# A band-attention stage: the softmax denominator from a ones block beside V

## The chip, the cores and the metric
The kernel runs on all 8 cores of one Trainium2 chip. Each core holds one batch element (4096 positions of width 1024) and the same weights; the cores do not talk to each other. The metric is the device time of the slowest core in microseconds. The median of three runs of the kernel before is 5129.18 us.

## The reference, cut to what matters
One layer of a streaming encoder: a feed-forward block, a mixer of three attention branches with gates, a second feed-forward block and a final norm. The change is in branch B, chunked band attention, 8 heads of width 64:

```python
def chunk_band_attention(q, k, v, rel_table):
    ...
    sc = jnp.einsum('bcqhd,bckhd->bchqk', qc, kb).astype(jnp.float32) * scale
    ...
    sc = sc + rel_table.astype(jnp.float32)[:, rel][None, None]
    valid = jnp.repeat(band_idx >= B_LEFT_CHUNKS, CHUNK, axis=1)
    sc = jnp.where(valid[None, :, None, None, :], sc, NEG)
    p = jax.nn.softmax(sc, axis=-1)
    o = jnp.einsum('bchqk,bckhd->bcqhd', p.astype(v.dtype), vb)
    return o.reshape(b, s, h * d)
```

A query sees its own chunk of 64 positions and the eight before it.

## The kernel before, in words
Activations are kept transposed, features on partitions and positions along the free dimension. A loop over eight tiles `t` of T = 512 positions does, for each: the first feed-forward block, the projections (`run_jobs`), branch A (differential attention over all earlier blocks, 4 heads), branch B, branch C (attention to 256 memory tokens, 4 heads), the gates and branch outputs, the output projection, and the second feed-forward block. Weights are streamed by SP's DMA queue from a bf16 copy in DRAM into a ring of four slots.

Each engine works through its own list in the order in which the program adds to it; a class `Sched` derives the semaphore waits from the ranges that operations read and write. A matmul is recorded at L435, an activation at L443 or L446, a two-operand VectorE operation at L450, a scalar-tensor-tensor at L457. No planner moves anything: a TensorE operation that waits holds all behind it.

Branch B works on head pairs `c` = 0 to 3 and, in each, on `half` = 0 and 1, so on eight heads in a tile. For each head it goes over the 128-position key blocks `j` of the band, eight in tiles 1 to 7 and four in tile 0. For a block: a score matmul of `bkT` with `bqT` (64 rows), an Exp on ScalarE into `etmp`, and a product with the exponentiated bias table `BT` on VectorE. The columns of the eight blocks are 128, 256, 384, 512, 512, 384, 256 and 128. Two blocks later come two matmuls with the same moving operand: the value matmul (`bvc`, 64 outputs) into bank `O`, and a ones-matmul (`cm`, 64 outputs) into bank `Ss`, which sums the weights. Both halves of a pair write to their own 64 partitions of the same two banks. At the start of a head the first three score matmuls come one behind the other, and at its end the last three blocks' value matmuls.

What follows a head, its tail, is a generator. Its first step runs at once; each further one when `tick()` is called, once a block, after the block's product. `b_tail` has three steps: Ln of `Ss`, Exp of minus that, product with `O` into `oT(1, c)`. The tail of branch A's heads, `a_tail`, is longer. Its row sums stand for two maps in the two halves of the partitions; it takes Ln and Exp, splits the result in a bf16 high and low part (cast and subtraction into `sqh`), and spreads each half over all partitions with matmuls by the selection matrices `CM_SEL0` and `CM_SEL1`. The tail of branch A's last head runs beside branch B's first two heads. `drain()` ends all tails before branch C.

Of the kernel before, what the change touches and what calls it, by code (L numbers as in the profile page):

```python
# [8 lines left out]
F32 = mybir.dt.float32  # L9
# [22 lines left out]
PV_LAM = 71  # L32
# [320 lines left out]
def build_program(S=SEQ, debug=False):  # L353
# [23 lines left out]
    bvc = sb("bvc", [128, 8, 512], BF16)  # L377
# [10 lines left out]
    pv = sb("pv", [128, NPV], F32)  # L388
# [136 lines left out]
    dma("sp", pv[:, :], pvec_d[:, :], "pvl", writes=[pv[:, :]])  # L525
# [7 lines left out]
    tt(lamt[:, 0:64], pv[:, PV_LAM:PV_LAM + 64], pv[:, PV_LAM + 64:PV_LAM + 128], ALU.mult)  # L533
    tt(lamt[:, 64:128], pv[:, PV_LAM + 128:PV_LAM + 192], pv[:, PV_LAM + 192:PV_LAM + 256], ALU.mult)
# [154 lines left out]
    for t in range(NT):  # L689
# [47 lines left out]
        def job_tm(slot, tb, dst):  # L737
            def gen():
# [4 lines left out]
                sc.add("act", lambda e: e.copy(out=dst, in_=p[:, :]), reads=[p[:, :]], writes=[dst])  # L743
# [44 lines left out]
        w = lazy_unit("in_bv", lambda sl, tb: job_tm(sl, tb, bvc[:, (t * 4 + tb) % 8, :]))  # L788
# [90 lines left out]
        for c in range(4):  # L879
            O = ps[(c % 2) * 2]  # L880
            Ss = ps[(c % 2) * 2 + 1]
            for half in range(2):
                hb = 2 * c + half
                rows = slice(half * 64, half * 64 + 64)
# [4 lines left out]
                for j in js + [None, None]:  # L889
# [14 lines left out]
                    if len(pend) > 2 or (j is None and pend):  # L904
                        pj, pc0, pc1, pE = pend.pop(0)
                        first = pj == jlo
                        last = pj == jhi
                        sk = pj % 8
                        mm(O[rows, pc0:pc1], bvc[:, sk, hb * 64:(hb + 1) * 64], pE[:, pc0:pc1],
                           start=first, stop=last, skip_group_check=True, tile_position=(0, half * 64))  # L910
                        mm(Ss[rows, pc0:pc1], C(CM_ONES, 64), pE[:, pc0:pc1],
                           start=first, stop=last, skip_group_check=True, tile_position=(0, half * 64))
                assert not pend

            def b_tail(c=c, O=O, Ss=Ss):
                r = f_next()
                act(r, Ss[:, :], AF.Ln)
                yield
                act(r, r, AF.Exp, scale=-1.0)
                yield  # L920
                tt(oT(1, c), O[:, :], r, ALU.mult)

            g = b_tail()
            next(g)
            tails.append(g)
# [113 lines left out]
```

How the kernel before makes its waits and increments, by code:

```python
        def run(engobj, e):  # L315
            for op in self.ops[e]:
                for (kind, key), val in op.waits:
                    if kind == "c":
                        s, v = rank[(key, val)]
                    else:
                        s, v = dsem[key], val
                    engobj.wait_ge(s, v)
                if op.fn is None:
                    continue
                inst = op.fn(engobj)
                if op.dma is not None:
                    inst.then_inc(dsem[op.dma[0]], 16)
                elif op.flag:
                    s, _ = rank[(e, op.pos)]
                    inst.then_inc(s, 1)
```

## Time and profile before

| | us |
|---|---|
| median of the runs (5126.15 to 5506.42) | 5129.18 |
| profiled execution, its own time | 5131.63 |
| its span, slowest core | 5130.1 |
| TensorE matmuls busy | 4424.0 (86%) |
| ScalarE busy | 2570.4 (50%) |
| VectorE busy | 1596.7 (31%) |
| mean granted TensorE clock, slowest core | 0.904 |

Busy shares are means over stages that differ. The granted clock is a share of 2.4 GHz: 1.00 is 2.4 GHz, 0.50 is 1.2 GHz. Matmuls overlap in the engine, so the duration of one (0.38 us for 512 columns at 1.00) is longer than the distance from one to the next (0.21 us); the start times of successive rows give the pace.

### The profile page before, as it was taken

To read this page: it belongs to the slowest core of one execution; us is meant where nothing else is said; L and a number is where in the kernel's file an instruction comes from. 1 tells how busy PE (TensorE), PEld (TensorE's weight loads), DVE (VectorE), ACT (ScalarE), POOL (GpSimd) and SP (SyncE) were. 2 spreads that over 40 slices of the span, in tenths; PEclk is the share of its full clock that TensorE was granted. 3 is DMA by queue.
4 is the path that set the end of the run, shared out by engine and by line. 5 is a ranking of instruction groups with operands and counts; after the bars stand their busy time and mean duration, and the time that the engine had idled before them with its cause. 6 is when DMAs were issued, how large, how long until landed. Compare 5 with 4: busy or idle time off the path is not lost.

```text
span 5130.1 us, 60919 instructions; the slowest of 8 cores (5114.1 to 5130.1 us)
## 1 busy us (share of the span) xinstructions
PE 4424.0 (86%) x19100; PEld 1785.2 (35%) x19100; DVE 1596.7 (31%) x2583; ACT 2570.4 (50%) x4503; POOL 106.8 (2%) x130
## 2 busy tenths in 40 slices
PE   1757677989898998998899898998989989899988
PEld 0323223424343343333343243433434324343333
DVE  0323323334333333324332243313433124331133
ACT  1315433466337643566347653476534855347653
POOL 0010000000000000000000000000000000000000
PEclk9877888989899898989899798998989979899889
DMA  9994996303441144203441044400443003430023
GB/s 151 173 158 75 155 167 171 122 6 132 156 136 34 66 141 155 95 1 116 155 142 43 5 144 156 134 19 13 150 155 127 13 1 140 156 132 29 1 99 119
DMA packets 98036, 531.36 MB, mean 104 GB/s; under 512 B 9280, under 2 KB 10432, under 8 KB 61248
## 3 DMA queue, kind: packets, MB, share of 16 engines
q1 hardware_dynamic: 88800, 471.54, 28.7%
q0 software_dynamic: 8928, 55.94, 9.0%
q8 instruction: 166, 2.72, 0.2%
q14 instruction: 142, 1.16, 0.1%
HBM read 566.60 MB, written 72.35 MB: 125 GB/s over the span
## 4 chain that ended last, share of the span: by engine, by line
PE 74%; DMA 11%; ACT 6%; DVE 4%; issue 4%; DVEq 0%; ACTq 0%; another core or an unknown queue 0%; POOL 0%; SPq 0%; POOLq 0%
PE psb L435 74%; DMA wring<-scr 7%; ACT ftmp L443 2%; DMA x_sb<-xT 2%; ACT ftmp L446 2%; ACT etmp L443 1%; DMA x_sb<-memT 1%; DVE U L457 1%; DVE ftmp L450 1%; DMA x_sb<-btab 1%; DVE etmp L450 1%; DVE qn L457 0%; ACT sqh L443 0%; ACT U L443 0%; DVE sqh L450 0%
## 5 line engine op out<-in xcount | busy, mean ns | idle before, releaser
L435 PE MATMUL psb<-hT,wring 128*128 128x512 bf16 (+1 forms) x8480 | 1980.0, 390 | 142.2 <-DVE hT L457 62.6
L435 PEld LDWEIGHTS psb<-hT,wring 128*128 128x128 bf16 x8480 | 841.1, 100 | 1248.7 <-issue 317.4
L443 ACT ACTIVATE etmp<-psb 128x512 bf16<-128x512 f32 (+3 forms) x1696 | 821.9, 530 | 405.0 <-PE psb L435 401.1
L435 PE MATMUL psb<-U,wring 128*128 128x512 bf16 x4096 | 939.3, 384 | 61.4 <-DMA wring<-scr 53.3
L443 ACT ACTIVATE ftmp<-psb 128x512 f32<-128x512 f32 x448 | 267.7, 597 | 678.6 <-PE psb L435 678.6
L435 PEld LDWEIGHTS psb<-U,wring 128*128 128x128 bf16 x4096 | 403.1, 99 | 558.1 <-issue 93.8
L443 ACT ACTIVATE U<-x_sb 128x512 bf16<-128x512 f32 (+1 forms) x226 | 141.2, 632 | 897.1 <-DVE x_sb L457 620.1
L435 PE MATMUL psb<-etmp,cm 128*128 128x512 bf16 (+7 forms) x1696 | 561.0, 391 | 0.0
L450 DVE TENSOR_TENSOR ftmp<-ftmp,psb 128x512 f32<-128x512 f32 x416 | 283.3, 687 | 799.3 <-ACT ftmp L443 775.0
L443 ACT ACTIVATE ftmp<-ftmp 128x512 f32<-128x512 f32 (+1 forms) x677 | 426.1, 630 | 55.4 <-ACT ftmp L446 0.8
L446 ACT ACTIVATE ftmp<-ftmp,sm 128x512 f32<-128x512 f32 x544 | 392.5, 722 | 51.3 <-ACT ftmp L443 1.1
L435 PE MATMUL psb<-etmp,avc 128*128 128x512 bf16 (+3 forms) x1152 | 334.8, 373 | 0.0
L435 PE MATMUL psb<-U,cm 128*128 128x512 bf16 (+1 forms) x264 | 104.5, 438 | 261.7 <-ACT U L443 261.6
L435 PE MATMUL psb<-U,akT 64*128 64x512 bf16 (+3 forms) x1152 | 259.6, 375 | 38.1 <-ACT etmp L443 23.0
L457 DVE SCALAR_TENSOR_TENSOR x_sb<-psb,x_sb 128x512 f32<-128x512 f32 x128 | 88.5, 692 | 574.4 <-PE psb L435 574.4
L450 DVE TENSOR_TENSOR U<-ftmp,psb 128x512 bf16<-128x512 f32 x352 | 241.9, 687 | 39.2 <-PE psb L435 3.2
L450 DVE TENSOR_TENSOR etmp<-etmp,BT 128x128 bf16<-128x128 bf16 (+1 forms) x480 | 153.9, 324 | 316.5 <-ACT etmp L443 310.6
L435 PE MATMUL psb<-etmp,bvc 128*64 128x128 bf16 (+1 forms) x480 | 210.8, 440 | 39.4 <-DVE etmp L450 39.0
L435 PEld LDWEIGHTS psb<-etmp,cm 128*128 128x128 bf16 (+1 forms) x1696 | 190.8, 113 | 132.1 <-issue 11.2
L450 DVE TENSOR_TENSOR ftmp<-etmp,psb 128x512 f32<-128x512 bf16 x192 | 132.1, 688 | 300.7 <-ACT etmp L443 257.5
L446 ACT ACTIVATE ftmp<-psb,smb 128x512 f32<-128x512 f32 x192 | 129.8, 676 | 112.6 <-PE psb L435 112.6
L837 DVE COPY ftmp<-psb 128x512 f32<-128x512 f32 x32 | 22.1, 690 | 502.1 <-PE psb L435 502.1
(62 smaller groups left out, 2210.3 us busy)
## 6 DMA issues: line engine op xcount, KB each, us to landing
wring<-scr SPq DMA_DIRECT2D x250, 1024.0 KB, 5.1
wring<-scr SPq DMA_DIRECT2D x128, 704.0 KB, 4.1
wring<-scr SPq DMA_DIRECT2D x96, 768.0 KB, 4.8
scr<-wall POOLq DMA_DIRECT2D x33, 1024.0 KB, 24.4
x_sb<-xT SPq DMA_DIRECT2D x16, 1024.0 KB, 7.9
outT<-U SPq DMA_DIRECT2D x8, 2048.0 KB, 13.8
scr<-wall POOLq DMA_DIRECT2D x16, 704.0 KB, 21.8
scr<-wall POOLq DMA_DIRECT2D x12, 768.0 KB, 24.6
```

Source lines behind the costliest of these rows:

```text
L435: sc.add("pe", lambda e: e.matmul(out, lhsT, rhs, start=start, stop=stop, **kw), reads=[lhsT, rhs], writes=[out])
L443: sc.add("act", lambda e: e.activation(out=out, in_=in_, func=func, scale=scale), reads=rd, writes=[out])
L446: sc.add("act", lambda e: e.activation(out=out, in_=in_, func=func, bias=bias, scale=scale), reads=rd, writes=[out])
L450: sc.add(eng, lambda e: e.tensor_tensor(out=out, in0=in0, in1=in1, op=op), reads=[in0, in1], writes=[out])
L457: sc.add(eng, lambda e: e.scalar_tensor_tensor(out=out, in0=in0, scalar=scalar, in1=in1, op0=op0, op1=op1), reads=rd, writes=[out])
L837: sc.add("dve", lambda e: e.tensor_copy(out=fb, in_=ps[1][:, :]), reads=[ps[1][:, :]], writes=[fb])
```

## The change
The value buffer `bvc` becomes 768 columns wide for each block: for each head pair 64 columns of the first head's values, 64 ones, and 64 of the second's. The weights of the value matmul are a window of 128 columns, values and ones, or ones and values, so one matmul gives a head's output on one half of the partitions and its denominator on the other. The ones-matmuls are gone. Each head has a bank `Ob` of its own and a tail of its own, in six steps: Ln, Exp, cast and subtraction, two selection matmuls that bring the reciprocal to the partitions of the output, a copy out of PSUM, and the product. The value projection's copy into `bvc` is done in two pieces. Three memsets at the start write the ones and clear `sqh` and `qn`, whose unused halves the selection matmuls read. To make room, the `a_lambda` parameters are loaded into a temporary.

```diff
-    bvc = sb("bvc", [128, 8, 512], BF16)
+    bvc = sb("bvc", [128, 8, 768], BF16)
...
+    memset(bvc[:, :, :].rearrange("p s (c w) -> p (s c) w", w=192)[:, :, 64:128], 1.0)
+    memset(sqh[:, :, :], 0.0)
+    memset(qn[:, :, :], 0.0)
...
-                sc.add("act", lambda e: e.copy(out=dst, in_=p[:, :]), reads=[p[:, :]], writes=[dst])
+                if isinstance(dst, tuple):
+                    bslot = bvc[:, dst[1], :].rearrange("p (c w) -> p c w", w=192)
+                    pin = p[:, :].rearrange("p (c h d) -> p c h d", c=4, h=2)
+                    for hh in range(2):
+                        o_ap = bslot[:, :, 128 * hh:128 * hh + 64]
+                        i_ap = pin[:, :, hh, :]
+                        sc.add("act", lambda e, o_ap=o_ap, i_ap=i_ap: e.copy(out=o_ap, in_=i_ap),
+                               reads=[p[:, :]], writes=[o_ap])
...
-            O = ps[(c % 2) * 2]
-            Ss = ps[(c % 2) * 2 + 1]
             for half in range(2):
                 hb = 2 * c + half
+                Ob = ps[(c % 2) * 2 + half]
...
-                        mm(O[rows, pc0:pc1], bvc[:, sk, hb * 64:(hb + 1) * 64], pE[:, pc0:pc1],
-                           start=first, stop=last, skip_group_check=True, tile_position=(0, half * 64))
-                        mm(Ss[rows, pc0:pc1], C(CM_ONES, 64), pE[:, pc0:pc1],
-                           start=first, stop=last, skip_group_check=True, tile_position=(0, half * 64))
+                        vaug = bvc[:, sk, c * 192 + 64 * half:c * 192 + 64 * half + 128]
+                        mm(Ob[:, pc0:pc1], vaug, pE[:, pc0:pc1],
+                           start=(pj == jlo), stop=(pj == jhi), skip_group_check=True)
...
-            def b_tail(c=c, O=O, Ss=Ss):
-                r = f_next()
-                act(r, Ss[:, :], AF.Ln)
-                yield
-                act(r, r, AF.Exp, scale=-1.0)
-                yield
-                tt(oT(1, c), O[:, :], r, ALU.mult)
+                def b_tail(c=c, half=half, Ob=Ob):
+                    orows = slice(half * 64, half * 64 + 64)
+                    srows = slice((1 - half) * 64, (1 - half) * 64 + 64)
+                    r = f_next()
+                    act(r[srows, :], Ob[srows, :], AF.Ln)
+                    yield
+                    act(r[srows, :], r[srows, :], AF.Exp, scale=-1.0)
+                    yield
+                    rhi = q_next()
+                    rlo = q_next()
+                    sc.add("dve", lambda e: e.tensor_copy(out=rhi[srows, :], in_=r[srows, :]),
+                           reads=[r[srows, :]], writes=[rhi[srows, :]])
+                    tt(rlo[srows, :], r[srows, :], rhi[srows, :], ALU.subtract)
+                    yield
+                    pbc = ps_next()
+                    sel = C(CM_SEL1 if half == 0 else CM_SEL0)
+                    mm(pbc[:, :], sel, rhi, start=True, stop=False)
+                    mm(pbc[:, :], sel, rlo, start=False, stop=True)
+                    yield
+                    sc.add("act", lambda e: e.copy(out=r[orows, :], in_=pbc[orows, :]),
+                           reads=[pbc[orows, :]], writes=[r[orows, :]])
+                    yield
+                    tt(oT(1, c)[orows, :], Ob[orows, :], r[orows, :], ALU.mult)
```

TensorE's list at the start of a head with a tail before it (tile 1, a head in the middle of branch B), before the change; `U,bkT` are score matmuls, `etmp,bvc` value matmuls, `etmp,cm` ones-matmuls:

```order
619 L435 MATMUL psb<-etmp,cm 64x128
620 L435 MATMUL psb<-U,bkT 128x128
621 L435 MATMUL psb<-U,bkT 128x256
622 L435 MATMUL psb<-U,bkT 128x384
623 L435 MATMUL psb<-etmp,bvc 64x128
624 L435 MATMUL psb<-etmp,cm 64x128
625 L435 MATMUL psb<-U,bkT 128x512
626 L435 MATMUL psb<-etmp,bvc 64x256
627 L435 MATMUL psb<-etmp,cm 64x256
```

The same place after the change; `qn,cm` are the two selection matmuls of the head before:

```order
590 L435 MATMUL psb<-etmp,bvc 128x128
591 L435 MATMUL psb<-U,bkT 128x128
592 L435 MATMUL psb<-U,bkT 128x256
593 L435 MATMUL psb<-U,bkT 128x384
594 L435 MATMUL psb<-qn,cm 128x512 x2
595 L435 MATMUL psb<-etmp,bvc 128x128
596 L435 MATMUL psb<-U,bkT 128x512
597 L435 MATMUL psb<-etmp,bvc 128x256
```

The selection matmuls stand between the third score matmul and the first value matmul of every head.

VectorE's list for one head after the change: `etmp,BT` are the bias products, the cast and the `qn` subtraction are new, and so is the half-height product into `U`:

```order
363 L450 TENSOR_TENSOR etmp<-etmp,BT 128x256
364 L935 CAST qn<-ftmp 64x512
365 L450 TENSOR_TENSOR qn<-ftmp,qn 64x512
366 L450 TENSOR_TENSOR etmp<-etmp,BT 128x384
367 L450 TENSOR_TENSOR etmp<-etmp,BT 128x512 x2
368 L450 TENSOR_TENSOR U<-psb,ftmp 64x512
369 L450 TENSOR_TENSOR etmp<-etmp,BT 128x384
370 L450 TENSOR_TENSOR etmp<-etmp,BT 128x256
```

The cast and the subtraction stand behind the second bias product, the product into `U` behind the fifth.

At the end of branch B the last tail is drained; TensorE's list there after the change, `U,mkT` being the first scores of branch C:

```order
656 L435 MATMUL psb<-etmp,bvc 128x384
657 L435 MATMUL psb<-etmp,bvc 128x256
658 L435 MATMUL psb<-etmp,bvc 128x128
659 L435 MATMUL psb<-qn,cm 128x512 x2
660 L435 MATMUL psb<-U,mkT 128x512 x2
```

Before, the scores of branch C followed the last ones-matmul directly.

## Rows read from the trace of the kernel before

**Rows 1.** The page's chain by line.
```profile
PE psb L435 74%; DMA wring<-scr 7%; ACT ftmp L443 2%; DMA x_sb<-xT 2%; ACT ftmp L446 2%; ACT etmp L443 1%; DMA x_sb<-memT 1%; DVE U L457 1%; DVE ftmp L450 1%; DMA x_sb<-btab 1%; DVE etmp L450 1%; DVE qn L457 0%; ACT sqh L443 0%; ACT U L443 0%; DVE sqh L450 0%
```

**Rows 2.** Stretches: length, busy (instructions) of PE, PEld, DVE, ACT, POOL, clock, DMA, GB/s.
```profile
1104.65:1113.16 8.51, 7.92 (x25) 2.48 (x25) 3.11 (x9) 4.32 (x10) 0.00 (x0) 0.50 0.00 0
1113.16:1118.76 5.60, 4.86 (x26) 1.74 (x25) 2.60 (x8) 3.28 (x8) 0.00 (x0) 1.00 0.00 0
495.31:510.81 15.50, 10.85 (x25) 2.73 (x25) 2.76 (x4) 8.80 (x16) 0.00 (x0) 0.50 0.01 2
3559.57:3571.97 12.40, 6.05 (x26) 1.80 (x25) 2.77 (x4) 8.80 (x16) 0.00 (x0) 1.00 0.00 1
```

**Rows 3.** Stretches: sums over seven tiles of half 0, halves 1-7, half 1; tile 0.
```profile
sum 93.23, PE 68.82 PEld 20.14 DVE 41.94 ACT 41.65 POOL 0.00; mean PE 9.83 PEld 2.88 DVE 5.99 ACT 5.95 POOL 0.00
...
sum 385.74, PE 352.10 PEld 113.12 DVE 141.02 ACT 187.14 POOL 0.00; mean PE 50.30 PEld 16.16 DVE 20.15 ACT 26.73 POOL 0.00
...
sum 56.31, PE 52.73 PEld 16.46 DVE 22.04 ACT 26.68 POOL 0.00; mean PE 7.53 PEld 2.35 DVE 3.15 ACT 3.81 POOL 0.00
...
460.42:495.31 34.89, 26.92 (x86) 9.72 (x86) 11.94 (x34) 15.61 (x37) 0.00 (x0) 0.50 0.00 0
```

**Rows 4.** Timeline, start of half 0, tile 5: start, us, engine, line, operation, idle before.
```profile
3492.30 0.50 PE L435 MATMUL psb<-U,bkT 64*128 64x128 bf16 x3
...
3492.78 0.60 ACT L443 ACTIVATE ftmp<-psb 128x512 f32<-128x512 f32 x1
...
3494.48 0.29 DVE L450 TENSOR_TENSOR etmp<-etmp,BT 128x256 bf16<-128x256 bf16 x1 [0.60 <-ACT etmp L443]
3494.69 0.42 DVE L844 CAST sqh<-ftmp 128x512 bf16<-128x512 f32 x1
3495.21 0.69 DVE L450 TENSOR_TENSOR sqh<-ftmp,sqh 128x512 bf16<-128x512 f32 x1
...
3495.25 0.38 PE L435 MATMUL psb<-sqh,cm 128*128 128x512 bf16 x1 [2.45 <-DVE sqh L844]
...
3496.05 1.44 PE L435 MATMUL psb<-sqh,cm 128*128 128x512 bf16 x3 [0.42 <-DVE sqh L450]
```

**Rows 5.** Timeline, start of a half with a tail before it, tile 1.
```profile
1104.65 0.82 PE L435 MATMUL psb<-U,bkT 64*128 64x128 bf16 x3
1104.81 0.60 ACT L443 ACTIVATE ftmp<-psb 128x512 f32<-128x512 f32 x1 [1.14 <-PE psb L435]
...
1106.05 0.28 PE L435 MATMUL psb<-etmp,bvc 128*64 128x128 bf16 x1 [0.58 <-DVE etmp L450]
...
1106.51 0.29 DVE L450 TENSOR_TENSOR etmp<-etmp,BT 128x256 bf16<-128x256 bf16 x1 [0.60 <-ACT etmp L443]
```

**Rows 6.** Timeline, matmuls and last bias product of halves at clock 0.50, tile 5.
```profile
3519.68 0.28 PE L435 MATMUL psb<-U,bkT 64*128 64x128 bf16 x1
...
3520.44 0.22 DVE L450 TENSOR_TENSOR etmp<-etmp,BT 128x128 bf16<-128x128 bf16 x1 [0.81 <-ACT etmp L443]
...
3523.86 0.60 PE L435 MATMUL psb<-U,bkT 64*128 64x512 bf16 x1
...
3524.40 0.53 PE L435 MATMUL psb<-etmp,bvc 128*64 128x384 bf16 x1
...
3524.72 0.53 PE L435 MATMUL psb<-etmp,cm 128*64 128x384 bf16 x1
...
3525.18 0.50 PE L435 MATMUL psb<-U,bkT 64*128 64x384 bf16 x1
```

**Rows 7.** Timeline, start of the memory attention, tile 5.
```profile
3559.57 0.61 PE L435 MATMUL psb<-U,mkT 128*128 128x512 bf16 x2
...
3560.96 1.07 ACT L443 ACTIVATE etmp<-psb 128x512 bf16<-128x512 f32 x2
```

**Rows 8.** Timeline, the differential attention before, at clock 1.00, tile 5.
```profile
3480.79 0.59 PE L435 MATMUL psb<-etmp,cm 128*128 128x512 bf16 x2
...
3481.32 0.39 PE L435 MATMUL psb<-U,akT 64*128 64x512 bf16 x2
```

More of the change, by code:

```diff
@@ L387, in build_program @@
     cm = sb("cm", [128, NCM, 128], BF16)
-    pv = sb("pv", [128, NPV], F32)
+    pv = sb("pv", [128, PV_LAM], F32)
     sm = sb("sm", [128, 16], F32)
@@ L524, in build_program @@
     dma("pool", cm[:, :, :], cmat_d.rearrange("p (a b) -> p a b", a=NCM), "const", writes=[cm[:, :, :]])
-    dma("sp", pv[:, :], pvec_d[:, :], "pvl", writes=[pv[:, :]])
+    dma("sp", pv[:, :], pvec_d[:, 0:PV_LAM], "pvl", writes=[pv[:, :]])
+    lam_sb = ftmp[:, 1, 0:256]
+    dma("sp", lam_sb, pvec_d[:, PV_LAM:PV_LAM + 256], "laml", writes=[lam_sb])
     for k in range(LA):
@@ L532, in build_program @@
     lamt = ftmp[:, 0, 0:128]
-    tt(lamt[:, 0:64], pv[:, PV_LAM:PV_LAM + 64], pv[:, PV_LAM + 64:PV_LAM + 128], ALU.mult)
-    tt(lamt[:, 64:128], pv[:, PV_LAM + 128:PV_LAM + 192], pv[:, PV_LAM + 192:PV_LAM + 256], ALU.mult)
+    tt(lamt[:, 0:64], lam_sb[:, 0:64], lam_sb[:, 64:128], ALU.mult)
+    tt(lamt[:, 64:128], lam_sb[:, 128:192], lam_sb[:, 192:256], ALU.mult)
     sc.add("dve", lambda e: e.reduce_sum(out=sm[:, 4:5], in_=lamt[:, 0:64], axis=mybir.AxisListType.X),
@@ L742, in gen @@
                        start=(kc == 0), stop=(kc == 7))
-                sc.add("act", lambda e: e.copy(out=dst, in_=p[:, :]), reads=[p[:, :]], writes=[dst])
+                if isinstance(dst, tuple):
[6 more added lines that the diff above has]
+                               reads=[p[:, :]], writes=[o_ap])
+                else:
+                    sc.add("act", lambda e: e.copy(out=dst, in_=p[:, :]), reads=[p[:, :]], writes=[dst])
                 return
@@ L787, in build_program @@
         jobs += [w(c) for c in range(4)]
-        w = lazy_unit("in_bv", lambda sl, tb: job_tm(sl, tb, bvc[:, (t * 4 + tb) % 8, :]))
+        w = lazy_unit("in_bv", lambda sl, tb: job_tm(sl, tb, ("bv", (t * 4 + tb) % 8)))
         jobs += [w(tb) for tb in range(4)]
@@ L905, in build_program @@
                         pj, pc0, pc1, pE = pend.pop(0)
-                        first = pj == jlo
-                        last = pj == jhi
                         sk = pj % 8
-                        mm(O[rows, pc0:pc1], bvc[:, sk, hb * 64:(hb + 1) * 64], pE[:, pc0:pc1],
-                           start=first, stop=last, skip_group_check=True, tile_position=(0, half * 64))
-                        mm(Ss[rows, pc0:pc1], C(CM_ONES, 64), pE[:, pc0:pc1],
-                           start=first, stop=last, skip_group_check=True, tile_position=(0, half * 64))
+                        vaug = bvc[:, sk, c * 192 + 64 * half:c * 192 + 64 * half + 128]
@@ L927, in build_program @@
+                g = b_tail()
+                next(g)
+                tails.append(g)
         drain()
```

3 lines of the change are left out of this document (removed).

## The prediction

> **What bounds the kernel now.** I read the page first: in its list of the chain by line, TensorE's matmuls hold 74% of the span [rows 1], so a change that takes matmuls out pays only where TensorE is really the last to finish. The change touches one stage, the band attention, so I cut that stage out of the timeline. A "half" below is one head of it, numbered 0 to 7 in a tile, from the first of its three score matmuls to the first of the next head's; "a tail" is the normalisation that follows a head pair.
>
> The view of stretches shows two kinds of halves [rows 2]. At a granted clock of 0.50 (1.2 GHz) a half with a tail in it lasts 8.51 us, and TensorE is busy for 7.92 of them. At 1.00 (2.4 GHz) a half lasts 5.60 us with 4.86 busy. Halves 1 to 7 of tiles 1 to 7 take 385.74 us together, 56.31 of them in half 1, so halves 2 to 7 take (385.74 - 56.31) / 42 = 7.84 us each: mostly the lower clock. The seven halves 0 take 93.23 us, 13.3 each. Tile 0 runs its halves 1 to 7 in 34.89 us, wholly at 0.50 [rows 3].
>
> Why half 0 is so long is the key to this forecast. There the tail of head 3 of the stage before sits in TensorE's queue behind the third score matmul. It needs ScalarE's Ln and Exp, VectorE's cast and VectorE's subtraction before TensorE may multiply by the selection matrix. TensorE starts its scores at 3492.30, idles 2.45 us, does one selection matmul at 3495.25, idles 0.42 us, and goes on at 3496.05 [rows 4]. The change puts just such a chain into every half.
>
> **What goes.** 480 ones-matmuls. In a half of tiles 1 to 7 they have 128+256+384+512+512+384+256+128 = 2560 columns; at the 0.43 us that 512 columns cost at the lower clock that is 2.13 us, at 2.4 GHz half of it. The value matmuls keep their columns and have 128 outputs for 64. The chain of score, Exp and multiply by the bias table is unchanged.
>
> **What comes, per half.** Two selection matmuls, a cast and a subtraction on VectorE, a copy on ScalarE, and Ln, Exp and the last multiplication once a half where they stood once in two. The half-height forms I cost like the full-height ones of the same 512 columns: Ln 0.60 us, cast 0.42, subtraction 0.69 [rows 4]; copy about 0.6 like any ScalarE pass of 512. That is the upper bound; the lower, if half the partitions took half the time, would shorten the chain by under a microsecond a half. I take the upper one, since the score matmuls, on 64 rows, are also paced by their columns [rows 6].
>
> **The new bubble.** Offsets from the start of the scores (QK0). Ln starts at +0.16, and the second bias multiply at +1.86 (1104.65 to 1106.51) [rows 5]. From that multiply it is +0.21 to the cast, +0.73 to the subtraction, +0.77 to the first selection matmul and +1.57 to the second (3494.48 to 3494.69, 3495.21, 3495.25, 3496.05) [rows 4]. So in the new kernel the selections start at +2.63 and +3.43, and the first value matmul comes at 3.43 + 0.43 = +3.86. A cross-check: half 0 now has its second selection at +3.75; it has one ScalarE copy ahead of Ln, which costs 0.32 (Ln at +0.48 for +0.16), which gives +3.43 too. Today the first value matmul comes at +1.40 with a tail [rows 5], and somewhat sooner without.
>
> **The rest of the half, lower clock.** Score to value costs 0.54 for 512 columns (0.43 and 0.11 for a switch between array shapes), and the last matmul on values to the next score 0.46 for 384 (0.32 and 0.14) [rows 6]. Replaying the new order: QK3 +4.10, QK4 +4.99, QK5 +5.98, QK6 +6.98, QK7 +7.87. The last Exp and multiply need their own time: multiply at QK7 + 0.76, taking 0.23 [rows 6], and in the new kernel it is queued behind one more 0.68 us product and one more copy, so I put it at +8.63 and the last value matmul at +8.99. Next half: **+9.24**, against 7.84. At the lower clock TensorE gives up 2.13 us of columns, and the bubble with its two selection matmuls takes 2.5 or more back, and the tail end about 0.4 more.
>
> **The same at 2.4 GHz.** The bubble is set by ScalarE and VectorE and does not shrink: first value matmul +3.65, then scores come quickly but the Exps queue with the copy between them (five Exps and a copy, each followed by a multiply), and the next half starts at **+8.05**. TensorE's own clock hardly matters once ScalarE and VectorE set the pace; both ends are above 5.60 and above 7.84.
>
> **The sum for a tile (1 to 7), lower clock / full clock.** Half 0: its bubble is there already and its own waits hide most of the saving, -0.8 / -0.8 (one value pair after the bubble and two at the end). Half 1: the leftovers of head 3's tail, an Exp and a product on VectorE, come ahead of the new cast, about 0.6 each by the passes of 512 columns in rows 4, so its bubble is 1.2 longer: 9.24 + 1.2 - 8.04 = +2.4, or 8.05 + 1.2 - 8.04 = +1.2. Halves 2 to 7: 6 x 1.40 = +8.4, or 6 x 0.21 = +1.3. The end of the stage: the last tail is now drained before the memory attention, and its two selection matmuls stand ahead of that stage's scores. Today the first Exp there starts 1.39 us after the scores at 3559.57 [rows 7]. The new chain, with the durations and hand-overs of rows 4, is Ln at +0.16, Exp about 0.7 later, cast 0.7 after that (+1.58), subtraction +2.10, second selection +2.94, scores at +3.15 to +3.4, and the first Exp, behind the copy, at +3.95 to +4.2: +2.8 / +2.5. Together +12.8 / +4.2, times seven +90 / +29.
> Tile 0 has four blocks a half and stands at 0.50 throughout. The same replay, with an Exp of 512 columns first, gives 6.35 for each of halves 2 to 7 and about 8 for half 1 with its leftovers, 46.1 for 34.89 [rows 3]; with -0.4 for half 0 and +2.8 at the end, +14.
> Costed at nothing: the value projection's copy in two pieces (TensorE works on the next projection's eight matmuls meanwhile; without that cover 32 more passes of under 0.60 us, 19 us at most), and at the start three VectorE memsets and one more small DMA, under the wait for the bias table's DMA. SP's queue is moved by that one DMA alone.
>
> Total +104 at the lower clock, +43 at the full one.
>
> **Which clock.** Row first: a half at 0.50 has TensorE 93% busy (7.92 of 8.51), while the memory attention holds 1.00 with TensorE busy for 6.05 us of 12.40 [rows 2]. The band stage's matmuls use half the rows or half the outputs of the array, those of the memory attention all. What the engine did before its clock fell is in rows 4: it was idle for 2.45 us, the next selection matmul still took 0.38, and the three behind it 0.43 each. Such a bubble comes in every half now. Against it, value matmuls of full width may bring the clock back within a half. I take the lower clock for five parts in six: +94. The profiled execution is 5131.63 us (its span 5130.1), so 5226 in its own terms; it stands 2.4 above the median of the runs, so **5223 us**, 1.8% slower than 5129.18.
> The Trainium skill ("TensorE: Matmul & The Clock Gate", Part 1) says that the gate is set by how busy the engine has recently been, and names no shape of matmul. By that, new idle time could only lower the clock and the sum would be +104, or 5233 us; the busy half at 0.50 above speaks against so simple a rule.
>
> **Rivals.**
> 1. The lower clock throughout, and the memory attention falls to it too, since its scores now come after an idle stretch. Tile 0 shows the price: 15.50 us at 0.50 for 12.40 at 1.00 [rows 2], 3.1 a tile. +104 + 22 = +126: 5255 us. For it: the fall in rows 4; against: in the later tile shown the clock is back as the memory attention starts. Chance 0.27.
> 2. The full-width value matmuls keep the clock up: +43, 5172 us. Chance 0.14.
> 3. Not slower. The switch between array shapes disappears with the narrow value matmuls. At full clock, without the 0.1 at each of ten switches behind the bubble, ScalarE alone sets the half at about 7.5: halves 2 to 7 give 6 x -0.35 = -2.1, half 1 +0.7, half 0 -2.5, the end +2.5, so -10 over seven tiles, and +9 in tile 0: 5128 us. It decides from a half of 7.8 us down. Against it: the stage before already has score matmuls of 64 rows beside full ones, and two of 512 columns take 0.53 to the next scores, 2 x 0.215 and 0.10 for the switch, at full clock [rows 8]. Chance 0.05.
> The skill ("TensorEngine Tiling (Array Packing)", Key Properties) has a change of tiling mode drain the engine; by it the switches stay, since scores remain at 64 rows, and rows 8 agree with 0.10 us.
> 4. The change does not do what it says, the tails overlapping so badly that a half passes 9.6 us: above 5255. Chance 0.04.
> My forecast, between +75 and +115: 0.50.
>
> **The numbers.** A run of this kernel tells about 2% (102.6 us, 5231.8) from no change. Over that lie rivals 1 and 4 and about a fifth of my own case: 0.31 + 0.10 = 0.41. Faster by 2% has no case of its own; I leave 0.02. Within: 0.57. The range, 5160 to 5258, takes in both clocks and the memory attention at the lower one; rivals 3 and 4 are left out.
>
> **What would show it.** TensorE idle about 2 us and 0.4 us around the first selection matmul, its releaser VectorE's cast and subtraction of qn; halves 2 to 7 at 8.8 to 9.3 us; first Exp of the memory attention 4 us after the last value matmul; TensorE's busy time down by about 100 us while the span grows. I am wrong if halves are under 8 us, if the granted clock in the stage rises above 0.9, or if the selection matmuls start within 2 us of the scores.

## The result and the profile after

The changed kernel takes 5265.2 us (median of 9 runs) beside 5138.21 us for the kernel before in the same runs. The ratio is 1.0256, with a 95% interval of 1.0232 to 1.0279: slower, by more than was forecast (5223 us, 5160 to 5258) and outside that range. The profiled execution took 5265.2 us, its span 5263.6 us on core 5, 133.5 us more than the span before on core 2. In some executions the cores of one die, or of both, ran at a lower clock from start to end; apart from the two medians above, every time, ratio and row below is of an execution, or of a core of a die, without this.

The page of the changed kernel (busy time by engine, chain by line, and the group of the selection matmuls with the idle time ahead of them), for [rows 1]:

```profile
PE 4424.3 (84%) x18748; PEld 1751.6 (33%) x18748; DVE 1690.4 (32%) x2746; ACT 2646.8 (50%) x4663; POOL 107.0 (2%) x130
...
PE psb L435 70%; DMA wring<-scr 7%; ACT ftmp L443 3%; ACT etmp L443 2%; DMA x_sb<-xT 2%; ACT ftmp L446 2%; DVE qn L450 1%; DVE U L457 1%; DMA x_sb<-memT 1%; DVE ftmp L450 1%; DVE etmp L450 1%; DVE U L450 1%; DMA x_sb<-btab 1%; DVE qn L935 1%; DVE qn L457 0%
...
L435 PE MATMUL psb<-qn,cm 128*128 128x512 bf16 x192 | 99.6, 519 | 201.2 <-DVE qn L935 144.0
```

Some 350 fewer matmuls are recorded, and TensorE's busy time is the same to 0.3 us: each that is left takes longer, at the lower clock. The chain has moved from TensorE (74% to 70%) to ScalarE and VectorE. The last group holds the 128 new selection matmuls (two in each of 64 heads) and 64 old ones, the rotation of q and k in the projections, which reads the same kinds of buffers. Together they have 201.2 us of idle time ahead of them, 144.0 of it until VectorE's cast.

The view of stretches, the sums over seven tiles of half 0, of halves 1 to 7 up to the first score of the memory attention, and of half 1, then tile 0's halves 1 to 7, for [rows 3]:

```profile
sum 85.53, PE 52.47 PEld 12.95 DVE 41.96 ACT 41.58 POOL 0.00; mean PE 7.50 PEld 1.85 DVE 5.99 ACT 5.94 POOL 0.00
...
sum 491.62, PE 340.78 PEld 85.70 DVE 219.13 ACT 253.46 POOL 0.00; mean PE 48.68 PEld 12.24 DVE 31.30 ACT 36.21 POOL 0.00
...
sum 75.13, PE 47.85 PEld 12.02 DVE 34.16 ACT 38.40 POOL 0.00; mean PE 6.84 PEld 1.72 DVE 4.88 ACT 5.49 POOL 0.00
...
464.55:514.58 50.03, 28.14 (x75) 6.29 (x75) 24.18 (x55) 25.75 (x54) 0.00 (x0) 0.50 0.00 1
```

Half 0 took 85.53 us for 93.23, half 1 75.13 for 56.31, and halves 1 to 7 491.62 for 385.74. Two neighbouring halves of tile 5 of the changed kernel, for [rows 2]:

```profile
3626.91:3636.07 9.16, 6.76 (x19) 1.71 (x18) 4.13 (x11) 4.86 (x11) 0.00 (x0) 0.50 0.00 0
3636.07:3645.59 9.52, 6.84 (x19) 1.72 (x18) 4.30 (x11) 4.97 (x11) 0.00 (x0) 0.50 0.00 1
```

Both are at a granted clock of 0.50, that is 1.2 GHz (a figure between 0.50 and 1.00 is a mean over a stretch with both), and TensorE is busy for 6.8 us of 9.2 to 9.5. The memory attention, from its first score to the first gate matmul, two tiles and the sum over seven; behind it the sum in the kernel before:

```profile
1182.63:1199.55 16.92, 10.29 (x26) 2.57 (x25) 3.46 (x5) 9.49 (x17) 0.00 (x0) 0.60 0.00 0
...
3667.59:3681.99 14.40, 10.13 (x25) 2.64 (x24) 2.77 (x4) 8.27 (x15) 0.00 (x0) 0.56 0.00 0
...
sum 104.95, PE 69.09 PEld 17.95 DVE 20.77 ACT 60.32 POOL 0.00; mean PE 9.87 PEld 2.56 DVE 2.97 ACT 8.62 POOL 0.00
```

```profile
sum 88.12, PE 43.48 PEld 12.64 DVE 19.37 ACT 62.25 POOL 0.00; mean PE 6.21 PEld 1.81 DVE 2.77 ACT 8.89 POOL 0.00
```

The memory attention takes 14.99 us a tile for 12.59, with granted clocks of 0.56 and 0.60 in the tiles shown (0.50 to 0.83 in the seven) for 0.95 to 1.00 before. Not all of the growth is the clock. In tiles 1 and 3 the first gate matmul behind the stage waits 2.35 us for the product of the last head:

```profile
1199.55 1.01 PE L435 MATMUL psb<-hT,wring 128*128 128x512 bf16 x2 [2.35 <-DVE U L450]
```

The program hands out PSUM banks in turn (`ps_next`), and each tail now takes one more; counted through the program, the bank of that gate matmul is in these two tiles `ps[2]`, which the last head's output still occupies. In the kernel before, it was such a bank in tile 4 alone, and the wait 0.84 us.

The timeline of one half of the changed kernel, for [rows 4, 5]:

```profile
3626.91 0.82 PE L435 MATMUL psb<-U,bkT 64*128 64x128 bf16 x3
3627.08 0.59 ACT L443 ACTIVATE ftmp<-psb 64x512 f32<-64x512 f32 x1 [0.83 <-PE psb L435]
3627.57 0.26 ACT L443 ACTIVATE etmp<-psb 128x128 bf16<-128x128 f32 x1
...
3628.86 0.29 DVE L450 TENSOR_TENSOR etmp<-etmp,BT 128x256 bf16<-128x256 bf16 x1 [0.70 <-ACT etmp L443]
3629.06 0.41 DVE L935 CAST qn<-ftmp 64x512 bf16<-64x512 f32 x1
3629.58 0.69 DVE L450 TENSOR_TENSOR qn<-ftmp,qn 64x512 bf16<-64x512 f32 x1
...
3629.62 0.59 PE L435 MATMUL psb<-qn,cm 128*128 128x512 bf16 x1 [1.89 <-DVE qn L935]
...
3630.41 0.58 PE L435 MATMUL psb<-qn,cm 128*128 128x512 bf16 x1 [0.20 <-DVE qn L450]
...
3630.79 0.31 PE L435 MATMUL psb<-etmp,bvc 128*128 128x128 bf16 x1
...
3635.33 0.81 PE L435 MATMUL psb<-etmp,bvc 128*128 128x384 bf16 x3 [0.30 <-DVE etmp L450]
...
3636.07 0.82 PE L435 MATMUL psb<-U,bkT 64*128 64x128 bf16 x3
3636.24 0.59 ACT L443 ACTIVATE ftmp<-psb 64x512 f32<-64x512 f32 x1 [0.83 <-PE psb L435]
3636.86 0.28 ACT L443 ACTIVATE etmp<-psb 128x128 bf16<-128x128 f32 x1
```

The steps forecast can be read off: selection matmuls at +2.71 and +3.50 us after the scores (forecast +2.63 and +3.43), idle 1.89 and 0.20 us, first value matmul at +3.88 (+3.86), an idle 0.30 us ahead of the last three value matmuls, and the next scores at +9.16 (+9.24). The neighbouring half takes 9.52; halves 2 to 6 of the seven tiles are of these two lengths in turn, with few exceptions. The end of the stage, for [rows 7]:

```profile
3664.09 0.26 PE L435 MATMUL psb<-etmp,bvc 128*128 128x128 bf16 x1 [0.20 <-DVE etmp L450]
...
3666.42 0.59 PE L435 MATMUL psb<-qn,cm 128*128 128x512 bf16 x1 [2.07 <-DVE qn L935]
...
3667.21 0.59 PE L435 MATMUL psb<-qn,cm 128*128 128x512 bf16 x1 [0.20 <-DVE qn L450]
...
3667.59 1.06 PE L435 MATMUL psb<-U,mkT 128*128 128x512 bf16 x2
...
3668.60 1.08 ACT L443 ACTIVATE etmp<-psb 128x512 bf16<-128x512 f32 x2
```

The first Exp of the memory attention comes 4.5 us after the last value matmul started (3664.09 to 3668.60).

### The profile page after: what moved, and what is told of

It reads as the page before. It is cut to its first block, busy times and chain, and to the rows that moved or that the text cites. A ratio compares the mean times of both kernels' runs of the same rounds, so it can differ in the third digit from the quotient of the medians.

```text
span 5263.6 us, 60896 instructions; the slowest of 8 cores (5246.4 to 5263.6 us)
## 1 busy us (share of the span) xinstructions
PE 4424.3 (84%) x18748; PEld 1751.6 (33%) x18748; DVE 1690.4 (32%) x2746; ACT 2646.8 (50%) x4663; POOL 107.0 (2%) x130
## 4 chain that ended last, share of the span: by engine, by line
PE 70%; DMA 10%; ACT 8%; DVE 6%; issue 5%; DVEq 0%; ACTq 0%; POOL 0%; another core or an unknown queue 0%; SPq 0%; POOLq 0%
PE psb L435 70%; DMA wring<-scr 7%; ACT ftmp L443 3%; ACT etmp L443 2%; DMA x_sb<-xT 2%; ACT ftmp L446 2%; DVE qn L450 1%; DVE U L457 1%; DMA x_sb<-memT 1%; DVE ftmp L450 1%; DVE etmp L450 1%; DVE U L450 1%; DMA x_sb<-btab 1%; DVE qn L935 1%; DVE qn L457 0%
## 5 line engine op out<-in xcount | busy, mean ns | idle before, releaser
L443 ACT ACTIVATE ftmp<-psb 128x512 f32<-128x512 f32 (+1 forms) x480 | 286.4, 597 | 698.7 <-PE psb L435 698.7
L443 ACT ACTIVATE ftmp<-ftmp 128x512 f32<-128x512 f32 (+2 forms) x709 | 446.2, 629 | 57.7 <-ACT ftmp L446 2.6
L435 PE MATMUL psb<-etmp,cm 128*128 128x512 bf16 (+1 forms) x1216 | 361.3, 376 | 0.0
L435 PE MATMUL psb<-qn,cm 128*128 128x512 bf16 x192 | 99.6, 519 | 201.2 <-DVE qn L935 144.0
L435 PE MATMUL psb<-etmp,bvc 128*128 128x128 bf16 (+1 forms) x480 | 199.4, 447 | 14.9 <-DVE etmp L450 14.9
L435 PE MATMUL psb<-U,bkT 64*128 64x128 bf16 (+1 forms) x480 | 187.6, 443 | 5.1 <-DVE ftmp L450 5.0
```

The source lines that it names most:

```text
L435: sc.add("pe", lambda e: e.matmul(out, lhsT, rhs, start=start, stop=stop, **kw), reads=[lhsT, rhs], writes=[out])
L443: sc.add("act", lambda e: e.activation(out=out, in_=in_, func=func, scale=scale), reads=rd, writes=[out])
```

## Experiments

Theory A: TensorE, which works in order, waits for the tail's chain in every head, and that is the loss. Theory B: TensorE has less to do, and its clock falls. Theory C: the added passes of ScalarE and VectorE are the bound.

### The wait alone: nothing to wait for

```diff
-                    sc.add("dve", lambda e: e.tensor_copy(out=rhi[srows, :], in_=r[srows, :]),
-                           reads=[r[srows, :]], writes=[rhi[srows, :]])
-                    tt(rlo[srows, :], r[srows, :], rhi[srows, :], ALU.subtract)
```

> The changed kernel without the cast and the subtraction, so the selection matmuls read what lies in their operand and the denominators are not those of the reference; TensorE has the same matmuls in the same places and nothing of the tail to wait for. It prices the wait alone. Wait theory: idle ahead of the selections gone, selections at +0.7, first value matmul at +1.6 to +1.9 us instead of +3.88, halves 2 to 7 at 7.2 to 7.5 us at the lower clock instead of 9.3, the drain 2.5 us shorter, 5130 to 5150 us; the clock stays at 0.50 by the earlier runs. If the extra matmuls and passes were the cost: above 5220.

Measured: 5112.2 us in one execution, beside 5123.6 to 5136.3 of the kernel before. A half and the memory attention of tile 5:

```profile
3520.50:3527.60 7.10, 6.34 (x18) 1.71 (x19) 3.20 (x9) 5.07 (x11) 0.00 (x0) 0.50 0.00 0
3556.61:3569.88 13.27, 7.60 (x25) 2.14 (x25) 2.77 (x4) 8.93 (x17) 0.00 (x0) 0.82 0.00 1
```

The half is 7.10 us for 9.16, although all the matmuls are there. Halves 1 to 7 of tiles 1 to 7 together take 353.2 to 353.4 us on each of the eight cores, for 491.4 to 491.8 in the changed kernel. Taking out the wait for two VectorE passes, and the passes with it, gives 153 us of the changed kernel's 5265. What the two passes cost by themselves this run does not separate; VectorE was busy for 4.13 us of a half of 9.16. The 153 us are more than the loss of 127 us, so without the wait the change would not be slower than the kernel before, as far as one execution tells. It was better than expected (5130 to 5150). The clock in the half is 0.50 here too, so theory B is not what separates this run from the changed kernel.

### The selection matmuls two blocks later

```diff
                     tt(rlo[srows, :], r[srows, :], rhi[srows, :], ALU.subtract)
                     yield
+                    yield
+                    yield
```

> The changed kernel with the two selection matmuls of each band tail issued two blocks later (behind the fifth score matmul instead of the third); the work is the same. Theory A (TensorE waits in its queue for Ln, Exp, cast and subtraction): by then the subtraction is done, the idle 1.9 + 0.2 us in each half goes, halves 2 to 7 fall from 9.3 to about 7.3 us at the lower clock, the whole from 5265 to about 5150 us. Theory B (the loss is the lower granted clock of a TensorE that has less to do): the work per half is unchanged, so the clock stays at 0.5 and halves stay at 8.5 us or more, 5220 us or more. Theory C (ScalarE's and VectorE's extra passes are the bound): halves stay at 9.3, no change.

Measured: 5203.9 us in one execution, halves of 8.22 and 8.30 us. The direction is theory A's, the size is half of what it gave. Timeline of a half:

```profile
3588.99 1.03 PE L435 MATMUL psb<-qn,cm 128*128 128x512 bf16 x2
...
3590.28 0.50 PE L435 MATMUL psb<-U,bkT 64*128 64x384 bf16 x1
...
3590.87 0.49 ACT L443 ACTIVATE etmp<-psb 128x384 bf16<-128x384 f32 x1 [1.12 <-PE psb L435]
...
3591.39 0.58 ACT L946 COPY ftmp<-psb 64x512 f32<-64x512 f32 x1
...
3593.50 0.23 DVE L450 TENSOR_TENSOR etmp<-etmp,BT 128x128 bf16<-128x128 bf16 x1
...
3593.87 0.27 PE L435 MATMUL psb<-etmp,bvc 128*128 128x128 bf16 x1 [0.59 <-DVE etmp L450]
...
3594.07 0.82 PE L435 MATMUL psb<-U,bkT 64*128 64x128 bf16 x3
```

The selection matmuls no longer wait. But now the sixth score stands behind them and the third value matmul, ScalarE idles 1.12 us for it, the copy (L946) comes ahead of the last Exps, the product of the tail ahead of the last bias product, and TensorE waits 0.59 us at the end of the half. Moving the matmuls moved a part of the wait. Here theory C has a share too: with the early wait gone, the tail's own product on VectorE holds back the last value matmul.

### No spreading: Ln writes to the output's partitions

The sums already lie in 64 equal rows. Ln can read them on one half of the partitions and write on the other.

```diff
-                    act(r[srows, :], Ob[srows, :], AF.Ln)
+                    act(r[orows, :], Ob[srows, :], AF.Ln)
                     yield
-                    act(r[srows, :], r[srows, :], AF.Exp, scale=-1.0)
+                    act(r[orows, :], r[orows, :], AF.Exp, scale=-1.0)
                     yield
...
                     tt(oT(1, c)[orows, :], Ob[orows, :], r[orows, :], ALU.mult)
```

> The changed kernel without the spreading: Ln reads the 64 rows of sums and writes its result to the 64 partitions of the output, so the selection matmuls, cast, subtraction and copy are gone and the tail has three steps, once a half. Theory A: no TensorE work waits for a tail; halves 2 to 7 at about 6.5 us at the lower clock (8.24 less 2.13 of ones-matmuls, plus Ln and Exp in every half), the start of the memory attention as before the change; 5050 to 5085 us, faster than before. Theory B: less work still for TensorE, clock 0.5 throughout, memory attention slow, no better than 5130. Theory C: ScalarE's and VectorE's extra passes go as well, so it cannot tell A from C; the first run does.

Measured: ratio to the kernel before 0.9971, interval 0.9928 to 1.0014, no change; its times are 5116.9 to 5126.6 us, some 35 us above the upper end of what theory A gave (5050 to 5085). A half, and the memory attention:

```profile
3520.30:3527.62 7.32, 5.91 (x17) 1.57 (x16) 3.20 (x9) 4.55 (x10) 0.00 (x0) 0.50 0.00 0
3548.97:3564.73 15.76, 10.87 (x25) 2.82 (x26) 2.77 (x4) 8.90 (x16) 0.00 (x0) 0.50 0.00 0
```

The half takes 7.3 us and not 6.5: TensorE is idle for 1.4 us of it, mostly at the border of two heads. And the memory attention takes 15.76 us at a clock of 0.50, although no selection matmul holds it up. Over the seven tiles it takes 105 to 111 us on the eight cores, for 88 to 92 in the kernel before. A part of what the lighter stage gains is lost there, and a part at the border.

### The layout alone

```diff
-    bvc = sb("bvc", [128, 8, 512], BF16)
+    bvc = sb("bvc", [128, 8, 768], BF16)
...
-                        mm(O[rows, pc0:pc1], bvc[:, sk, hb * 64:(hb + 1) * 64], pE[:, pc0:pc1],
+                        mm(O[rows, pc0:pc1], bvc[:, sk, c * 192 + 128 * half:c * 192 + 128 * half + 64], pE[:, pc0:pc1],
```

> The kernel before with only the new layout of the value buffer (its copy in two pieces), the three memsets and the separate load of the lambda parameters; both matmuls for each block and the old tail stay. The changed kernel starts its first band stage 5 us later than before. All theories of the stage: no change in the band stage; if the start and the copies matter, +3 to +8 us over before; otherwise 0.

Measured: 5124.2 and 5130.2 us, like the kernel before beside it (5123.2 to 5128.8, and two at 5180 and 5190). The layout, the copy in pieces and the start cost nothing, as forecast. (The 5 us by which tile 0's band stage started later were a difference between cores: on core 2 of the changed kernel it was 0.9.)

### The idle place filled with matmuls

```diff
                     sel = C(CM_SEL1 if half == 0 else CM_SEL0)
+                    for _ in range(4):
+                        mm(pbc[:, :], C(CM_ONES), hT[:, 0, :])
                     mm(pbc[:, :], sel, rhi, start=True, stop=False)
```

> The changed kernel with four extra matmuls of 512 columns on all rows and outputs, their results overwritten, just ahead of the two selection matmuls of each band tail, where TensorE is idle 1.9 us (4 x 0.43 = 1.7 us at 1.2 GHz). Theory A: the wait for the tail's chain stays; if the clock does not rise, no change (5265); if it rises to 1.00, halves come down to 8.05 to 8.4, set by ScalarE and VectorE, and the memory attention to 12 us, about 5190. Theory B (the clock is the loss): granted clock near 1.00 in the band stage and the time back at 5130 to 5150.

Measured: ratio 1.0264 (1.024 to 1.0289), 5259.3 and 5263.2 us: no change from the changed kernel. A half and the memory attention:

```profile
3600.82:3609.98 9.16, 8.59 (x24) 2.15 (x23) 4.12 (x11) 4.86 (x11) 0.00 (x0) 0.50 0.00 1
3659.89:3674.28 14.39, 10.12 (x25) 2.63 (x24) 2.77 (x4) 8.26 (x15) 0.00 (x0) 0.55 0.00 0
```

TensorE is busy for 8.59 us of 9.16 and still at 0.50. The half is as long as without the filling, to 0.01 us: the chain over ScalarE and VectorE sets it. The clock did rise in some halves: in 8 of the 49 of this core (5 to 11 on the others) it is about 0.69, and they take 8.81 to 8.95 us, such as this one of tile 1:

```profile
1147.96:1156.78 8.82, 7.38 (x24) 2.08 (x23) 4.22 (x11) 4.86 (x11) 0.00 (x0) 0.69 0.01 2
```

In the changed kernel none of the 49 rises on any core. What the full clock would be worth in this stage, theory B's question, this run does not tell, since no half reached it.

### What sets the clock: narrow, filled, doubled

Three runs ask why the halves and the memory attention lost their clock. The kernel before with the ones-matmul for one block of each head only (the denominators are those of that block):

```diff
-                        mm(Ss[rows, pc0:pc1], C(CM_ONES, 64), pE[:, pc0:pc1],
-                           start=first, stop=last, skip_group_check=True, tile_position=(0, half * 64))
+                        if pj == (jlo if t == 0 else jlo + 3):
+                            mm(Ss[rows, :], C(CM_ONES, 64), pE[:, :],
+                               start=True, stop=True, skip_group_check=True, tile_position=(0, half * 64))
```

> The kernel before with the ones-matmul issued for only one block of each head (the one with all 512 columns), so the denominators are those of one block; the value matmuls stay 64 outputs wide and the old tail stays. It tells whether the lower clock of the run without spreading (granted 0.50 in every half, memory attention at 0.50) comes from the wider value matmuls or from TensorE having fewer columns to do. If fewer columns: the clock is 0.50 in the band stage and in the memory attention here too (halves about 6.9 us, memory attention 15 us). If the wider matmuls: clock as before the change, 0.55 to 0.70, halves 6 to 6.5, memory attention 12.4.

On core 5 (span 5072.9 us; this kernel has no ratio), a half and the memory attention of tile 5:

```profile
3481.86:3488.83 6.97, 6.44 (x19) 1.81 (x18) 3.11 (x9) 3.80 (x9) 0.00 (x0) 0.50 0.00 1
3523.45:3535.97 12.52, 7.41 (x25) 2.07 (x25) 2.77 (x4) 8.20 (x15) 0.00 (x0) 0.86 0.00 1
```

With 64 outputs, too, halves 1 to 7 of tiles 1 to 7 are all at 0.50, for 18 of 49 above 0.6 and 7 at 1.00 in the profile before. So for the halves the width of the value matmuls is not needed; taking the ones-matmuls away is enough. For the memory attention the answer is mixed: 12.5 to 14.8 us in tiles 1 to 7, at a mean clock of 0.60 to 0.79 on cores 4 to 7, between the kernel before (0.89 to 0.99 over its cores) and the one without spreading (0.50 to 0.59). Fewer matmuls account for a part; whether the rest is the width, or the tail of every head, was not separated.

The kernel without spreading, with its gaps filled:

```diff
+                        spare = ps[(hb + 2) % 4]
+                        if pj == jlo:
+                            for _ in range(2):
+                                mm(spare[:, :], C(CM_ONES), hT[:, 0, :])
+                        if pj == jhi:
+                            mm(spare[:, 0:256], C(CM_ONES), hT[:, 0, 0:256])
```

> The kernel without spreading (partition-shifted Ln), with extra full-width matmuls in its two idle places: two of 512 columns ahead of each head's first value matmul (idle 0.7 us), one of 256 ahead of the last (idle 0.2). If idle gaps keep the clock at 0.50: granted clock near 1.00 in the band stage, halves near 6 us, memory attention 12.4, 5040 to 5070. If the clock does not follow the gaps: no gain, halves 7.3 to 7.5, 5125 to 5135.

```profile
3524.29:3531.60 7.31, 6.91 (x20) 1.75 (x20) 3.20 (x9) 4.60 (x10) 0.00 (x0) 0.50 0.00 0
3553.37:3568.69 15.32, 10.43 (x23) 2.65 (x23) 2.77 (x4) 8.77 (x16) 0.00 (x0) 0.50 0.00 0
```

Ratio 1.0007 (0.9987 to 1.0026), busy for 6.91 us of 7.31, the clock 0.50. And each value matmul twice:

```diff
                         mm(Ob[:, pc0:pc1], vaug, pE[:, pc0:pc1],
                            start=(pj == jlo), stop=(pj == jhi), skip_group_check=True)
+                        mm(ps[(hb + 2) % 4][:, pc0:pc1], vaug, pE[:, pc0:pc1])
```

> The kernel without spreading, each value matmul issued twice (the second into a spare bank, never read): the columns of the kernel before, at full width. If the amount of work sets the clock: the clock is back, at least as high as before the change (0.6 to 1.0), memory attention 12.4 us; with 1.00 throughout halves are about 6 us and the whole 5050 to 5080, with 0.6 about 5110. If not: clock 0.50, halves 8.3 to 8.5, 5180 or more.

```profile
3557.57:3566.03 8.46, 7.32 (x24) 2.04 (x24) 3.21 (x9) 4.60 (x10) 0.00 (x0) 0.52 0.01 2
3591.38:3604.76 13.38, 7.75 (x27) 2.19 (x26) 2.77 (x4) 8.89 (x16) 0.00 (x0) 0.81 0.00 1
```

Ratio 1.0107 (1.0064 to 1.0151). The memory attention comes back to 12.6 to 13.6 us (0.84 to 0.93 over the cores). The half shown is at 0.52, but it is not typical: the half ahead of it is at 0.68,

```profile
3549.09:3557.57 8.48, 6.84 (x26) 2.01 (x25) 3.10 (x9) 4.37 (x10) 0.00 (x0) 0.68 0.00 0
```

and 14 to 22 of the 49 halves on a core are above 0.6, none at 1.00; in the kernel before they are 18 to 27, with 7 to 15 at 1.00. So doubling the value matmuls brings much of the clock back, in the memory attention most of all, while filling the gaps brought back nothing in the halves (none of 49 above 0.6 on any core) and little behind them. The time does not follow, because halves 2 to 7 are 8.3 to 8.7 us long at either clock: 8.48 at 0.68 and 8.53 at 0.50. In this stage more matmul work went with a higher clock; what exactly decides it stays open.

### The memory attention's first scores ahead of the drain

```diff
+        Es0 = c_scores(0)
         drain()
         for h in range(4):
...
+            Es = Es0 if h == 0 else c_scores(h)
```

> The changed kernel with the memory attention's first two score matmuls and Exps ahead of the drain of the last band tail. If the drain's wait holds the stage up: the last half to the first gate matmul falls by 2 to 3 us in each tile, 5265 to about 5243. If the memory attention also gets its clock back (no idle stretch ahead of its scores), 3 us more a tile: about 5220. If neither: 5265.

Measured: 5250.6 us in one execution, about 15 us less than the changed kernel; expected were 22 to 45. On core 5 the last half ends sooner (9.38 us for 12.83) and the memory attention gets longer (16.2 to 20.3 us for 13.6 to 16.9): the selection matmuls now stand ahead of its first value matmuls. Its clock does not come back (0.54 to 0.62 on cores 4 to 7), though its first scores follow without a pause. Rival 1 of the forecast gave the pause as the reason for the lower clock. This run alone says little on it, since the wait for the tail now lies inside the stage; the one without spreading, which has no such wait, speaks against it.

### A version that beats both

Without spreading, the pending value matmuls are carried over the border of two heads, so the next head's scores and Exps run beside them:

```diff
+        items = [(c, half, j) for c in range(4) for half in range(2) for j in range(jlo, jhi + 1)]
+        pend = []
+        for it in items + [None, None]:
...
+            if len(pend) > 2 or (it is None and pend):
+                pc, ph, pj, pc0, pc1, pE = pend.pop(0)
+                vaug = bvc[:, pj % 8, pc * 192 + 64 * ph:pc * 192 + 64 * ph + 128]
+                mm(ps[(pc % 2) * 2 + ph][:, pc0:pc1], vaug, pE[:, pc0:pc1],
+                   start=(pj == jlo), stop=(pj == jhi), skip_group_check=True)
+                if pj == jhi:
+                    g = b_tail(pc, ph)
```

> The kernel without spreading, and the pending value matmuls carried over from one head to the next, so that a head's last value matmuls stand behind the next head's first scores. The 1.3 us of idle at each head's border (0.72 ahead of the first value matmul, 0.2 at three other places) should go: at the lower clock 5120 columns (4.27 us) and 16 switches of 0.11 to 0.14 (2.0) give 6.3 us a half instead of 7.2, 50 us in all: about 5070, 1.1% under the kernel before. If TensorE, nearly without gaps, gets the full clock, ScalarE sets the half at about 5.2: 5020. If the border's idle time only moves: 5120.

Measured: 0.989 (0.9872 to 0.9907), 5069.2 to 5079.0 us. The whole band stage of tile 5 and the memory attention:

```profile
3463.99:3523.18 59.19, 49.32 (x133) 13.50 (x134) 28.53 (x78) 37.57 (x84) 0.00 (x0) 0.52 0.00 1
3523.18:3538.95 15.77, 10.88 (x26) 2.83 (x27) 2.77 (x4) 8.90 (x16) 0.00 (x0) 0.50 0.00 0
```

59.2 us for 67.3 before and 81.5 after the change, at a clock of 0.52. From one head's first score to the next's it is 6.58 and 6.82 us in turn; expected were 6.3. Then the memory attention's scores one head ahead as well:

```diff
+        nxt = c_scores(0)
         for h in range(4):
...
+            Es = nxt
+            if h < 3:
+                nxt = c_scores(h + 1)
```

> As the run with carried-over value matmuls and no spreading, and in the memory attention the scores and Exps of the next head are issued ahead of the current head's value matmuls. A head there takes 3.12 us at the full clock and 3.9 at the lower, with TensorE idle 1.2 to 1.6; ScalarE needs 2.3 (Ln, Exp, two Exps). Three of four heads gain 0.8 to 1.5: 2.5 to 4.5 us a tile, 20 to 35 in all over the run without this, about 5045.

Measured: **0.9821 (0.9805 to 0.9836)**, 5034.0 to 5045.1 us.

```profile
3441.02:3500.18 59.16, 50.70 (x136) 13.51 (x134) 28.52 (x78) 37.49 (x84) 0.00 (x0) 0.53 0.00 1
3500.18:3509.95 9.77, 8.12 (x25) 2.59 (x26) 2.08 (x3) 8.44 (x16) 0.00 (x0) 0.71 0.00 0
```

The memory attention takes 9.8 us for 12.4, at a mean clock of 0.71. The carrying over alone, on the kernel before:

> The kernel before with the same carrying over of pending matmuls from head to head and nothing else. At the lower clock its halves are already 93% matmuls, 7680 columns (6.4) and 16 switches (2.0) give 8.2 to 8.4: no change from that. If the last gaps decide when the clock comes back, more halves run at 1.00 (5.6 us and less): down to 5050. By the work theory (more matmul time per unit of time gives the clock back) I expect 5090 to 5125.

Its edit is the same loop with the old two matmuls and the old tail. One of its times can be compared, 5149.4 us beside 5123.6 to 5136.3: no gain is to be seen, and one execution does not say more. So both parts seem to be needed, fewer matmuls and no border; that is argued from this one time, not shown.

## Why the prediction was wrong

The direction and the mechanism (the wait) were right, the sum too small, and the step that failed is **Which clock**: the sum left the memory attention at the full clock, a term of nothing, where it fell to 0.50 to 0.83 and grew by 3.0 us a tile against the forecast, and it took 10 us off for a full clock in the halves that never came. Point by point, in us a tile, tiles 1 to 7 (core 2 before, core 5 after):

| step | forecast, lower clock | measured |
|---|---|---|
| half 0 | -0.8 | (85.53 - 93.23) / 7 = -1.1 |
| half 1 | +2.4 | (75.13 - 56.31) / 7 = +2.7 |
| halves 2 to 7, and the drain up to the first score | +8.4 and +3.4 | (416.49 - 329.43) / 7 = +12.4 |
| memory attention from its first score | 0.8 - 1.4 = -0.6 | (104.95 - 88.12) / 7 = +2.4 |
| sum | +12.8 | +16.4 |
| times seven | +90 | +115 |
| tile 0, with its memory attention | +14 | +11.6 |

(The forecast's +2.8 for the end of the stage is +3.4 to the first score, and from there 0.8 us to the first Exp where it was 1.4.) Together 127 us of the 133.5 by which the span grew; the other 7 lie outside these stages, where cores of one execution differ by more than that among themselves. In tile 0 the forecast was right up to the first score (+14.3), and its memory attention got shorter, 12.83 us at 0.81 for 15.50 at 0.50, though the ones-matmuls were gone and the drain stood ahead of it.

- **The bubble**: right to 0.1 us in each of its steps in the halves of 9.16 us; in those of 9.52 the selection matmuls come later, at +3.10 and +3.89 (3639.17 and 3639.96 behind 3636.07). The rows that gave it were those of the old bubble of half 0, a chain of the very same kind already in the trace.
- **The rest of the half**: 9.24 forecast, 9.16 and 9.52 in turn; the 9.52 was not foreseen (last section). The comparison is with halves of 7.84, a mean over halves of 8.23 and 8.51 at 0.50, of 5.60 at 1.00, and some in between.
- **The end of the stage**: forecast was that the first Exp comes 2.8 later in relation to the last value matmul; from 1.6 us (3559.36 to 3560.96) it went to 4.5, +2.9. Right.
- **TensorE's busy time** was to fall by about 100 us and did not: 4424.0 and 4424.3. The columns that went were made up for by the selection matmuls and by the lower clock of those that stayed, which is the same miss once more.
- **The memory attention**: left at the full clock in the sum. It grew by 2.4 us where -0.6 was forecast. These 3.0 us, 21 over seven tiles, are the biggest missing term. Some 4 of the 21 are the waits of the first gate matmul (2 x 2.35 for 0.84), a term that nobody had; the rest, some 17 us, is the clock: a head of it takes 3.91 us at 0.50 (1186.04 to 1189.95) and 3.12 at 1.00 (2391.41 to 2394.53). This core is at the long end, with 105 us over the seven tiles; the eight cores have 99 to 105, for 88 to 92 before. Rival 1 had the price, 22 us, and its total of 5255 us is within 0.2% of the result, in part by luck: the clock cost less, and the bank waits and the 7 us outside made up for it. Its chance was 0.27. Its reason, the idle stretch ahead, is not borne out: the run without spreading has no such stretch and the same lower clock, and tile 0 has the stretch and a higher clock than before.
- **Which clock in the halves**: behind half 0 the stage was at 0.50 on every core. The weight of one in six for the full clock took 10 us off the sum.
- **What was costed at nothing** did cost nothing (the layout alone).
- The columns given up and the selection's own matmuls were sized rightly: forecast were 2.13 - 0.86 = 1.27 us less for a half at the lower clock, and without the wait halves of 6.87 and 7.10 us stand beside 8.23 and 8.51 at 0.50 before, 1.4 less.

The Trainium skill's rule that I weighed ("TensorE: Matmul & The Clock Gate", Part 1: the gate is set by how busy TensorE has recently been) would have given 5233 us, nearer than my own mixture. The direction of that rule agrees with the run of doubled value matmuls, where more work brought much of the clock back. But a half with TensorE busy for 8.59 us of 9.16 stood at 0.50 here, and the memory attention before held 1.00 with 6.05 of 12.40, so the busy time of the profile does not predict the clock.

## What to carry to other kernels

Before a matmul is put into TensorE's list behind something that other engines must finish first, add up that chain and look for what stands behind the matmul: two small selection matmuls cost 2 us a head here, because nothing behind them could start. If a chain of the same kind is already in the trace, its rows can give the price; here they gave it to 0.1 us. When a change takes matmuls away, cost the next stage at the lower clock too. When it takes one more buffer from a pool handed out in turn, look at who gets which buffer behind it: two waits of 2.35 us came from that. And look for gaps at the loop's borders: the saved matmuls paid only once value matmuls were carried over the border.

## What the runs showed of the hardware

- A ScalarE pass on 64 partitions takes as long as on 128: Ln 0.59 us for 0.60, both of 512 columns; so does the cast (0.41 and 0.42).
- Ln can read PSUM on partitions 64 to 127 and write SBUF on 0 to 63, and the other way round, at the same 0.59 us (the kernel without spreading).
- A pass behind one that works on the upper 64 partitions starts later: the Exp behind Ln came after 0.49 us in one half (3627.08 to 3627.57) and 0.62 in the next (3636.24 to 3636.86). The halves of 9.16 and 9.52 us go with it (the first of them has its tail's sums on the lower 64 partitions); in the run without spreading, where each Ln has one side above, it was about 0.62 in both kinds. That this is the cause was not tested.
- Halves with TensorE busy for more than 90% of the time stood at a granted clock of 0.50: 7.92 of 8.51 us in the kernel before, 8.59 of 9.16 with the idle place filled, 6.91 of 7.31 with the gaps filled. With the idle place filled, 5 to 11 of 49 halves on a core rose to about 0.69; with the value matmuls doubled, 14 to 22 rose above 0.6.
